# Eight late pairs of expert weights, each in four transfers of 112, 7, 7 and 2 rows

**Profile.** One profiled execution on the slowest core, in us unless ns is written; L12 is line 12 of the kernel. 1 busy time (PEld: TensorE's weight loads), 2 busy tenths in 40 slices (PEclk: granted clock), 3 DMA queues, 4 the chain that ended last, 5 costly groups with the idle time before them and its releaser, 6 DMA issues.

```text
span 1616.5 us, 34378 instructions
## 1 busy us (share of the span) xinstructions
PE 1557.2 (96%) x15486; PEld 1033.5 (64%) x15486; DVE 619.7 (38%) x1049; ACT 437.5 (27%) x674; POOL 37.6 (2%) x32
## 2 busy tenths in 40 slices
PE   7999999999999999999999999999999998899986
PEld 7987776899988987776755434554346542355422
DVE  5686866555635686866411110102001020010101
ACT  4565523544534565523300110001000010000110
POOL 0000030000000000030100000000000000000000
PEclk9999999999999999999999999999999999999999
DMA  8433323545655433324999999999999999999995
GB/s 310 162 131 130 131 70 114 182 162 203 238 186 177 158 131 131 130 92 148 427 425 404 421 428 426 425 425 427 428 427 425 424 427 428 426 425 426 426 428 226
DMA packets 41698, 473.25 MB, mean 293 GB/s; under 512 B 4752, under 2 KB 4880, under 8 KB 6224
## 3 DMA queue, kind: packets, MB, share of 16 engines
q1 hardware_dynamic: 41040, 468.86, 71.8%
q0 software_dynamic: 512, 2.17, 0.4%
HBM read 469.97 MB, written 1.05 MB: 291 GB/s over the span
## 4 chain that ended last, share of the span: by engine, by line
PE 74%; DMA 14%; DVE 8%; ACT 3%; issue 1%; SPq 0%; DVEq 0%; ACTq 0%
PE bank L628 65%; DMA pairs_low<-stream 10%; DMA pairs_high<-stream 2%; DVE ring_a_r L1894 2%; DVE arena L1894 2%; PE bank L1316 1%; PE bank L1084 1%; DVE arena L1900 1%; DVE arena L2092 1%; DMA smalls<-small 1%; ACT high_a L1524 1%; ACT arena L1587 1%; DVE arena L2089 1%; PE bank L1076 1%; DVE xn L1894 1%
## 5 line engine op out<-in xcount | busy, mean ns | idle before, releaser
L628 PE MATMUL bank<-pairs_high,hsel 128*32 128x256 f32 (+1 forms) x4352 | 339.9, 409 | 6.2 <-DMA pairs_high<-stream 5.5
L628 PEld LDWEIGHTS bank<-pairs_high,hsel 128*32 128x32 f32 (+1 forms) x4352 | 164.2, 114 | 167.5 <-issue 80.8
L1894 DVE TENSOR_TENSOR ring_a_r<-ring_a,high_a 128x2048 fp32r<-128x2048 f32 x81 | 186.2, 2304 | 88.6 <-ACT high_a L1524 88.4
L1894 DVE TENSOR_TENSOR desk<-desk,bank 128x256 f32<-128x256 f32 (+1 forms) x84 | 29.1, 374 | 432.7 <-ACT desk L1808 432.7
L628 PE MATMUL bank<-pairs_high,actT 128*32 128x256 f32 (+1 forms) x2256 | 179.4, 411 | 8.3 <-DMA pairs_high<-stream 8.3
L1524 ACT ACTIVATE high_a<-ring_a 128x2048 fp32r<-128x2048 f32 x81 | 155.2, 1918 | 76.3 <-PE bank L628 72.9
L628 PE MATMUL bank<-hT_h,ring_a_r 128*128 128x256 f32 x592 | 167.4, 283 | 0.0
L628 PE MATMUL bank<-pairs_low,hsel 128*32 128x256 f32 (+1 forms) x1920 | 154.3, 412 | 7.5 <-DMA pairs_low<-stream 7.5
L628 PE MATMUL bank<-high_a,hT_h 128*128 128x512 f32 x384 | 155.1, 404 | 2.4 <-DVE ring_a_r L1894 2.2
L1808 ACT ACTIVATE desk<-bank 128x256 f32<-128x256 f32 (+1 forms) x84 | 26.2, 347 | 477.8 <-PE bank L628 477.8
L628 PE MATMUL bank<-high_a,hT_l 128*128 128x512 f32 x384 | 149.9, 390 | 0.0
(11 more groups left out here) (356 smaller groups left out, 1690.5 us busy)
## 6 DMA issues: line engine op xcount, KB each, us to landing
pairs_high<-stream SPq DMA_DIRECT2D x118, 2048.0 KB, 34.3
ring_a<-stream SPq DMA_DIRECT2D x107, 1024.0 KB, 4.8
pairs_low<-stream SPq DMA_DIRECT2D x49, 2048.0 KB, 34.9
pairs_low<-stream SPq DMA_DIRECT2D x2, 1024.0 KB, 42.9
resid<-x SPq DMA_DIRECT2D x2, 512.0 KB, 3.9
smalls<-final_g POOLq DMA_DIRECT2D x2, 512.0 KB, 8.3
y<-xn SPq DMA_DIRECT2D x2, 512.0 KB, 4.1
consts<-const SPq DMA_DIRECT2D x1, 1013.5 KB, 8.5
```

What stands on the lines that cost most here:

```text
L628: ins = mm(o, lhsT, rhs, start=start, stop=stop)
L1894: return v.tensor_tensor(o, i0, i1, op)
```

**Timings so far.**

| | before |
|---|---|
| time, median of 3 (lowest to highest) | 1619.99 us (1618.53 to 1620.39) |
| profiled execution: its time / span | 1618.29 / 1616.5 us |
| TensorE busy | 1557.2 us, 96% of the span |
| VectorE / ScalarE busy | 619.7 / 437.5 us |
| granted TensorE clock | 0.997 |
| read from HBM | 469.97 MB |
| pair transfers: into high slots / low slots, median from issue to landing | 34.3 / 34.9 us |
| chain that ended last | PE 74%, DMA 14%, DVE 8%, ACT 3% |

**Reference program.**

```python
def swiglu(t, w1, w3, w2):
    return (jax.nn.silu(t @ w1) * (t @ w3)) @ w2

def moe_swiglu(h, router, w1, w3, w2):
    ...
    top_v, top_i = lax.top_k(logits, TOP_K_EXPERTS)
    top_p = jax.nn.softmax(top_v, axis=-1)
    gate = jnp.sum(jax.nn.one_hot(top_i, N_EXPERTS, ...) * top_p[..., None], axis=1)
    y = jnp.zeros_like(t)
    for e in range(N_EXPERTS):
        y = y + gate[:, e:e + 1] * swiglu(t, w1[e], w3[e], w2[e])
```

**Patch.** The eight pairs before the last one (`PIECES - 4` down to `PIECES - 18`: the last two of the up part and the first six of the down part of the last expert) are loaded by four transfers each: rows 0 to 111, 112 to 118, 119 to 125 and 126 to 127. Each transfer adds 16 to the slot's semaphore, so the waits on it are raised by 48 for each such pair. The bytes, their places and the matmuls stay.

```diff
+SHIFTED = [PIECES - 4 - 2 * i for i in range(8)]
+
+
+def side_count(n):
+    return 48 * sum(pair_slot(m) == pair_slot(n) for m in SHIFTED if m <= n)
+
...
                 sp.dma_start(pair(n)[:, 0:PIECE], src[:, 0:PIECE]).then_inc(sem("last_half_in"), 16)
                 sp.dma_start(pair(n)[:, PIECE:2 * PIECE], src[:, PIECE:2 * PIECE]).then_inc(piece_in(n), 16)
+            elif n in SHIFTED:
+                sp.dma_start(pair(n)[0:112, :], src[0:112, :]).then_inc(piece_in(n), 16)
+                sp.dma_start(pair(n)[112:119, :], src[112:119, :]).then_inc(piece_in(n), 16)
+                sp.dma_start(pair(n)[119:126, :], src[119:126, :]).then_inc(piece_in(n), 16)
+                sp.dma_start(pair(n)[126:P, :], src[126:P, :]).then_inc(piece_in(n), 16)
             else:
                 sp.dma_start(pair(n), src).then_inc(piece_in(n), 16)
...
         def arrived(n, e=None):
-            uses = 16 * RING_USES[n]
+            uses = 16 * RING_USES[n] + (side_count(n) if n >= FIRST_EXPERT else 0)
             pe.wait_ge(piece_in(n), uses if e is None else e * (16 * EXP_PIECES // RING_OVER) + uses)
```

**Forecast.** Waiting for weights was taken to bound the kernel's end, with engines finishing unevenly; levelling them lets TensorE set the pace and saves 4.3 us, less a little for 24 more transfers: 1616.0 us, range 1613.5 to 1626.0.

**Effect.** Slower: a run takes 3.6% more time than it did.

The changed kernel takes 1677.33 us (median of 4, 1676.09 to 1679.41), the kernel before 1619.26 us (median of 4, 1618.09 to 1620.39): ratio 1.0365, 95% interval 1.0353 to 1.0378. It is about 58 us slower. The profiled execution took 1676.98 us, its span is 1675.1 us.

A forecast was written before the change was run, and what follows sets the result against it.

The forecast's parts named there:

- a row takes about 4.88 / 8 = 0.61 us: Loads of the last eight pairs before the final one: each row costs an engine about 0.61 us.
- nine engines lose 8, five gain 8, two gain 16: Rows over the eight cut pairs: nine engines end 4.9 us earlier, five near 1593.5 us, two near 1598.4 us.
- The premise: End of the run: the gain holds only if engines that run dry early get more rows; no row names them.
- 4.3 us forecast: Down part starts about 1.2 us sooner, near 1575.5 us; seven pairs of 3.55 us end it near 1600.3, not 1604.6.
- its own late engines: Two engines gaining 16 rows end near 1598.4 us in the last transfers and could eat most of the gain.
- The strongest way to the other side: Late engines are among the seven, gain 8 to 16 rows; last pairs land 5 to 10 us later, about 1626 us.
- More issue work: Issuing the last transfers: more work costs nothing, as the transfer ending last was issued 42.65 us before it landed.
- The work behind the last pair: The tail after the down part's matmuls was taken as unchanged.

**Why the prediction was wrong.**

The prediction was 1616.0 us within 1613.5 to 1626.0; measured were 1677.33 us. The main cause: the change writes a pair by transfers that cover only some of the 128 partitions, and then all 16 DMA engines, just as busy, move 203 to 210 GB/s instead of 427. Ten pairs that came every 4.88 us come every 10.75 us. That it is the side that writes SBUF is shown by two runs: halves of the same stretches in HBM written to all 128 partitions took 1618.52 us (ratio 0.9998, 0.9988 to 1.0008), and halves of the partitions filled from rows of the whole pair 1667.85 us (1.0302, 1.0282 to 1.0323).

- **The step that failed: "a row takes about 4.88 / 8 = 0.61 us".** The prediction counted each engine's rows (nine engines lose 8, five gain 8, two gain 16) and gave every row this price. 0.61 us was right for a row in a transfer of 128 rows, and the prediction carried it over to the same row in a transfer of 112, 7 or 2 rows, as if each engine's time depended on its own count of rows alone. In the trace a row takes about 1.30 us from 1550 to 1580 us, with all engines at a share of 1.01. The engines are no independent lanes; the rows moved from nine engines to seven were not the term that counted most.
- **The neighbours pay too.** Three pairs that were still loaded whole, issued before the first cut pair, started TensorE at 1553.18, 1564.01 and 1574.95 us, 10.8 and 10.9 us apart. The trace's records of single rows show the same: all 88 that began from 1546 to 1553 us took 1.15 us or more, where the kernel before has about 0.62 us. The rate halves near 1546 us, before any cut pair is complete. An estimate fits this: in the kernel before, the slowest engines would come to the first cut pair near 1563.38 - 4.88 = 1558.5 us, and the earliest engines ended some 12 us before the last (1589 against 1601 us), so they reach it near 1546 us. That the first rows of cut pairs slow every engine at once is read from the rate; which engine waits for which is not in the records.
- **What it is not.** Four transfers for each pair cut by columns took 1620.2 us, within 2.1 us of the kernel before, so it isn't the number of transfers. 112 and 16 rows, without a transfer of 7 or 2 rows, took 1665.99 us, and two halves of 64 rows 1666.44 us, so it is neither the small transfers nor the 7 rows of an engine. With the change's cut on one eighth of each pair's bytes the kernel took 1628.86 us, 10.7 us more, so the cost follows the bytes, not quite in proportion.
- **The rest of the loss.** The three small transfers in place of one of 16 rows cost the last 10 to 11 us (1677.33 against 1665.99 us). By an estimate some 4 us of it are their load on few engines: the two engines with the most rows ended at 1659.6 and 1660.4 us, the other 14 by 1656.3 us. What the places that they write add was not separated.
- **The premise failed too, for two engines.** The 4.3 us forecast held only if the engines that end early got the additional rows. The trace's records of single transfers, joined end to start (each begins within 0.05 us of the end of another), give each engine's total from 1500 us on, in rows of 16 KB. Before, eight engines have 139 to 147 and end by 1591.2 us, and eight have 162 to 166 and end from 1600.5 to 1602.0 us; with two halves of 64 rows it is the same, 143 to 148 and 161 to 166. In the changed kernel three have 137 to 139, eleven 154 to 167, two 174.5 and 177.5. So by these totals five of the early engines got more, but so did two of the late ones. By an estimate these two, with about ten rows more than the late ones before, would have ended some 6 us later even at 0.61 us a row: slower, not faster.
- **The sum also passed over its own late engines.** It had two engines end near 1598.4 us and the matmuls end at 1600.3 us; but the last pair alone takes 3.55 us, so by its own figures they could not end before 1601.9 us. The prediction did say that these two could eat most of the gain.
- **The strongest way to the other side was priced too low.** The prediction had the late engines get 8 to 16 rows more, for about 1626 us. By the totals above two of them got about ten more, but the price rested on the same 0.61 us. A doubling of every row's time had no place in the range.
- **What held.** More issue work is not what costs: SyncE was held up to 11.10 us at one transfer, but with one eighth of the bytes cut it was held for 4.09 us and the engines still moved 424 GB/s, with two halves of 64 rows the rate fell before the first held issue of a cut pair, and the changed kernel's rate stayed at 197 GB/s from 1610 to 1640 us, after the last issue. The work behind the last pair also stayed as it was: from the end of the last weights' matmuls to the end of the span 11.7 us (1675.1 - 1663.4) against 11.9 us (1616.5 - 1604.6).
- **What stays open.** Why rows written by a transfer of fewer than 128 partitions slow all 16 engines was argued, not shown: that engines then write the same place in SBUF is a theory that the runs agree with, and no run parts the set of partitions from the count of rows in a transfer.

The Trainium skill has part of this in "SBUF — State Buffer", section "Door 1: The DMA port swizzle": the DMA side of SBUF has 16 ports, partitions 0 to 63 reach eight of them and 64 to 127 the other eight, and eight ports carry about 218 GB/s. The trace of the two halves agrees nearly: 219 and 230 GB/s in two windows, against 427 GB/s with all 128 rows. The count of ports does not explain the rest: by the same table of the Trainium skill rows 0 to 111 reach all 16 ports, and with 112 and 16 rows the rate was 204 GB/s. The Trainium skill's "DMA: Bandwidth & Descriptors", section "The descriptor swizzle", adds that in a transfer of 128 partitions each engine writes a port of its own. No run here shows the ports themselves or which engine writes which; that no cut cost more than some 2 us while all 128 partitions stayed in each transfer agrees with it.

**What to carry to other kernels.**

A load that runs at the full rate of the DMA engines is better cut by columns, with all 128 partitions in every transfer (1620.2 us here, against 1618.15 us uncut); cut by rows, even into two equal halves, it ran here at half the rate (1666.44 us), and the uncut loads in front of it slowed as well. When the rate in a profile falls, look at the busy share beside it: if both fall, engines are out of work; if the share stays at 1.0, the same engines need longer for each row, and the question is what made the rows slower, not how they are shared out. A sum that moves rows from one engine to another takes it that a row costs the same wherever and with whatever it is written; here it did not.

**What the runs showed of the hardware that was not expected.**

- Transfers of 112 and 16 rows and of 64 and 64 rows gave nearly the same rate, 204 and 219 GB/s from 1550 to 1580 us, against 428 GB/s in the kernel before.
- The slowing is shared: with the cut rows in flight each of the 370 rows that began from 1550 to 1580 us took 1.06 to 1.92 us (mean 1.30), where 782 of 783 took 0.61 to 0.62 us in the kernel before. From 1546 us on rows of uncut pairs are among the slow ones.
- The 16 engines do not run in step: in the kernel before eight ran out of work from 1588.3 to 1591.2 us and eight from 1600.5 to 1602.0 us.
- Reading order in HBM did not matter at this size of row: every second row of 16 KB (220 GB/s) against consecutive rows (219 GB/s) into the same half of the partitions.
- TensorE, idle for about half of the time while it waited for pairs, was granted a mean clock of 0.67 to 0.79, and the matmuls of nine of the ten pairs took 5.2 to 6.6 us instead of 3.65 us. That hid in the waits, nearly to the end: the last 48 took 13.52 us, where 3.65 and 7.09 us had been enough at the full clock, but the last transfer, issued at 1597.55 us, landed 63.3 us later, near 1660.9 us. So the matmuls that need it could not have ended much before 1663.4 us, where they did.
